# The reciprocal of the attention denominators on VectorE, in place of logarithm and exponential on ScalarE

**Profile.** How to read it: one execution, slowest core, us unless ns; L and a number is a source line. 1 busy time by engine, 2 the same in 40 slices (tenths; PEclk the granted TensorE clock), 3 DMA queues, 4 the chain that set the end, 5 groups by cost and what they waited for, 6 DMA issues and landing times.

```text
span 516.1 us, 11744 instructions; the slowest of 8 cores (509.9 to 516.1 us)
## 1 busy us (share of the span) xinstructions
PE 406.8 (79%) x4244; PEld 221.0 (43%) x4244; DVE 368.8 (71%) x509; ACT 358.7 (70%) x558; POOL 59.5 (12%) x76
## 2 busy tenths in 40 slices
PE   0025789868788985988898795488999999997994
PEld 0025334333333332433343333366777777643441
DVE  1486756496587798988899563796777778467676
ACT  3111398969878977767868868786788878655552
POOL 1021000000000000000000000043342544400000
PEclk9999999979979997999999876688999999998999
DMA  8999952050020291203620027055000000356885
GB/s 235 333 312 223 205 133 81 0 164 1 8 75 3 85 165 37 81 1 83 161 43 3 0 65 262 1 79 89 4 3 3 4 3 4 125 173 184 302 314 210
DMA packets 15784, 54.95 MB, mean 106 GB/s; under 512 B 1648, under 2 KB 3824, under 8 KB 14064
## 3 DMA queue, kind: packets, MB, share of 16 engines
q1 hardware_dynamic: 12960, 45.81, 27.7%
q0 software_dynamic: 2768, 8.39, 10.1%
HBM read 52.10 MB, written 10.49 MB: 121 GB/s over the span
## 4 chain that ended last, share of the span: by engine, by line
PE 40%; ACT 19%; DVE 17%; issue 11%; DMA 11%; POOL 1%; SPq 1%; DVEq 1%; ACTq 0%; POOLq 0%
DMA big<-x 11%; PE ps L654 10%; PE ps L692 9%; PE ps L622 7%; PE ps L530 5%; PE ps L511 4%; DVE big L1077 3%; PE ps L525 2%; ACT L776 2%; DVE big L1107 2%; ACT big L886 2%; DVE big L1109 2%; ACT big L776 2%; DVE big L1073 2%; ACT big L712 2%
## 5 line engine op out<-in xcount | busy, mean ns | idle before, releaser
L530 PE MATMUL ps<-big 128*128 128x512 bf16 x384 | 91.6, 389 | 9.3 <-DVE big L1109 9.2
L886 ACT ACTIVATE big<-ps 128x1024 bf16<-128x1024 f32 x76 | 75.3, 1017 | 13.2 <-PE ps L622 12.5
L1171 DVE TENSOR_TENSOR big<-big 128x1024 bf16<-128x1024 bf16 x76 | 67.4, 918 | 23.4 <-ACT big L886 22.6
L654 PE MATMUL ps<-big 128*64 128x32 bf16 (+2 forms) x1784 | 73.9, 245 | 1.9 <-issue 1.5
L511 PE MATMUL ps<-big 128*128 128x512 bf16 x256 | 65.2, 411 | 9.7 <-DVE big L1109 5.4
L622 PE MATMUL ps<-big 64*128 64x32 bf16 (+1 forms) x984 | 51.6, 251 | 14.0 <-ACT big L886 10.3
L530 PEld LDWEIGHTS ps<-big 128*128 128x128 bf16 x384 | 37.2, 100 | 54.5 <-issue 16.1
L692 PE MATMUL ps<-big 128*128 128x512 bf16 x256 | 57.7, 387 | 3.5 <-DVE big L1225 3.5
L654 PEld LDWEIGHTS ps<-big 128*64 128x64 bf16 x1784 | 53.3, 124 | 13.6 <-issue 10.0
L511 PEld LDWEIGHTS ps<-big 128*128 128x128 bf16 x256 | 25.2, 104 | 55.8 <-issue 34.1
L622 PEld LDWEIGHTS ps<-big 64*128 64x128 bf16 x984 | 35.4, 136 | 31.1 <-issue 30.4
(11 more groups left out here) (118 smaller groups left out, 626.0 us busy)
## 6 DMA issues: line engine op xcount, KB each, us to landing
big<-x SPq DMA_DIRECT2D x32, 512.0 KB, 6.6
big<-w_ada SPq DMA_DIRECT2D x8, 1024.0 KB, 19.9
out<-big SPq DMA_DIRECT2D x15, 512.0 KB, 3.4
big<-w_att POOLq DMA_DIRECT2D x4, 1024.0 KB, 14.2
big<-w_ada SPq DMA_DIRECT2D x8, 512.0 KB, 4.5
big<-vscr SPq DMA_DIRECT2D x2, 2048.0 KB, 10.2
big<-w_lru POOLq DMA_DIRECT2D x8, 256.0 KB, 28.0
vscr<-big SPq DMA_DIRECT2D x1, 2048.0 KB, 12.2
```

The costliest lines, as they stand in the source:

```text
L530: ins = pe.matmul(o, lhsT=hT[:, kc, i * 128:(i + 1) * 128], rhs=W_[:, kc, :], start=(kc == 0), stop=(kc == 7))
L654: ins = pe.matmul(of, lhsT=lh, rhs=rh, start=fresh[what, a], stop=False, skip_group_check=True)
L886: act.activation(out=Pt[pt], in_=view(ps[:, sb_ * 512:sb_ * 512 + 1], [[512, 2], [1, 512]]), func=AF.Exp, scale=0.125).then_inc(sem("a_e"), 1)
L1171: dve.tensor_tensor(out=pv, in0=pv, in1=mview, op=ALU.mult).then_inc(sem("v_p"), 1)
```

**Timings so far.**

- median of 3 runs: 518.08 us (517.38 to 524.78)
- the profiled execution: 517.62 us
- its span, slowest core (cores: 509.9 to 516.1): 516.1 us
- busy, TensorE matmul: 406.8 us (79%)
- busy, VectorE: 368.8 us (71%)
- busy, ScalarE: 358.7 us (70%)
- busy, GpSimd: 59.5 us (12%)

**Task.**

```python
for (w, d) in ((128, 1), (512, 4), (2048, 16)):      # windows, dilations
    p = jnp.exp(scores - m); denom = jnp.sum(p, -1)
    out = (p @ vc) / denom; lse = m + jnp.log(denom)
wts = jax.nn.softmax(jnp.stack(lses), axis=0)
att = jnp.einsum('pbhs,pbhsd->bhsd', wts, jnp.stack(outs))
yb = att * jax.nn.silu(gb)
yb = rms_norm(yb, norm_att[l])
mix = concatenate([ya, yb]) @ w_out[l]
x = x + gate * rms_norm(mix, norm_post[l])
```

**Change tried.** The logarithm and the exponential of `att_recip` leave ScalarE. VectorE computes the reciprocal itself, from the PSUM bank of the denominators, directly ahead of the multiply that uses it; both are done one item later in VectorE's list than the multiply was. One wait of TensorE names the new semaphore.

```diff
@@ lru_ss (TensorE)
-                    pe.wait_ge(sem("a_ld"), 3)
+                    pe.wait_ge(sem("v_ld"), 2)
@@ ScalarE
-            def att_recip(i):
-                c, j, kind = items[i]
-                if kind != 4:
-                    return
-                pair = c * 4 + j
-                par = pair % 2
-                act.wait_ge(sem("t_pv"), i + 1)
-                if pair >= 2:
-                    act.wait_ge(sem("v_tn"), pair - 1)
-                act.activation(out=LD[par], in_=bank(5 + 2 * par), func=AF.Ln).then_inc(sem("a_ld"), 1)
-                act.wait_ge(sem("a_ld"), 2 * pair + 1)
-                act.activation(out=LD[par], in_=LD[par], func=AF.Exp, scale=-1.0).then_inc(sem("a_ld"), 1)
@@ ScalarE, loop over items
-                if 3 <= t < NI + 3:
-                    att_recip(t - 3)
@@ att_norm (VectorE)
-                dve.wait_ge(sem("a_ld"), 2 * pair + 2)
+                dve.wait_ge(sem("t_pv"), i + 1)
+                dve.reciprocal(out=LD[par], in_=bank(5 + 2 * par)).then_inc(sem("v_ld"), 1)
+                dve.wait_ge(sem("v_ld"), pair + 1)
                 if pair >= 1:
                     dve.wait_ge(sem("p_yb"), pair)
                 dve.tensor_tensor(out=TN, in0=bank(4 + 2 * par), in1=LD[par], op=ALU.mult)...
@@ VectorE, loop over items
-                if 3 <= t < NI + 3:
-                    att_norm(t - 3)
+                if 4 <= t < NI + 4:
+                    att_norm(t - 4)
```

**Outcome.** New time over old: 1.0875, so slower.

The changed kernel takes 563.88 us (median of 4 runs, 558.52 to 566.75) against 518.29 us for the kernel before: a ratio of 1.0875, 95% interval 1.0839 to 1.0911, or 45 us more. The forecast was 556 us, between 536 and 573.

The account below looks back on a forecast made before the run. TensorE sets the attention's pace before; VectorE was to set the stage's end after the change. 518 us, plus 30 of reciprocals beyond VectorE's slack, plus 8 of waits and lower clock, gave about 556 us, between 536 and 573.

Parts of the forecast that it names:

- VectorE would become the engine that sets the pace: Attention stage, 330 to 450 us: 88.7 us busy plus 61 us of reciprocals makes VectorE end it at 150 us, not 120.
- VectorE's 31 us of slack in the attention: From 330 to 450 us, where all 16 head pairs are normalised, VectorE is busy 88.7 of 120 us.
- ScalarE's relief is worth little: Attention: two operations a pair leave ScalarE, 19.7 us in all, but ScalarE does not set the pace.
- the 516 us that the prediction gave for a reciprocal as cheap as the multiply: Opposing case, attention: reciprocal streams at 0.688 us, 11 us fit the slack, about 516 us; within 2% had chance 0.12.
- The price of the reciprocal: VectorE, attention: 512 elements per partition for each of 16 pairs, 3.8 us each (3 to 4.5), 61 us in all.
- waits of that loop, and a lower clock ... add some 8 us: Attention: reciprocals ahead of masks delay TensorE's value products, with five probability buffers between; idling lowers its clock; 8 us.

**Why the prediction was right in direction and range, and where its sum was off.**

**The main cause is the length of the reciprocal on VectorE, in its place ahead of the masks.** It takes 3.35 us for 512 elements, 53.5 us for the 16 pairs, where ScalarE's two operations took 1.23 us a pair. With a copy of the same elements in the same place, 0.68 us, the kernel took 526.3 us instead of 563.9: 38 of the 45 us went with it. A reciprocal that read SBUF in place of the PSUM bank still took 3.345 us.

**That VectorE would become the engine that sets the pace: right for the ordinary pair.** The prediction set VectorE's 31 us of slack in the attention against the new work. In an ordinary pair of the changed kernel VectorE has 8.94 us of work without a gap but 0.17 us, five masks, a reciprocal and a multiply, where the pair took 6 to 7.3 us before; TensorE falls from about 98% busy to about 80%. Such pairs took 8.94 us at the upper level of TensorE's clock too (granted 1.00), so the clock does not explain them. The slack shows in a bend: with the reciprocal of half the elements the kernel took 534.9 us, 15.6 more than before, of which the bare copy already cost 7; the second half cost 29 us for 26 us of work (22.8 us on core 4 alone).

**That ScalarE's relief is worth little: not contradicted, but not isolated.** The kernel with the copy has the relief and only 0.68 us a pair more on VectorE, and still took 7 us more than before. So the 516 us that the prediction gave for a reciprocal as cheap as the multiply would not have come in this order.

**The price of the reciprocal: too high by about an eighth.** The prediction took 3.8 us, out of a bracket of 3 to 4.5, whose upper part came from the 8 ns by which a one-element reciprocal exceeds a one-element copy. The measured slope is 6.25 ns per element (1.746 us for 256, 3.346 for 512). That 8 ns comes near it is luck: the one-element reciprocals alone range from 152 to 164 ns. The Trainium skill, page "VectorE: DVE Perf Modes", section "First, the fixed hardware budget", says that the reciprocal is an iterative divide with a repeat count of 8. Taken as eight cycles an element at the 0.96 GHz of that page's "Specifications" this would be an estimate of 4.27 us; the measured 3.35 us decides, and is six such cycles an element.

**The step that failed: "waits of that loop, and a lower clock ... add some 8 us".** This term was an allowance without a working. With the measured 53.5 us the same sum gives 88.7 + 53.5 = 142 us for the stretch of 120, and 518 + 22 + 8 = 548 us; 564 came. The remainder is 23 us and not 8. That the forecast of 556 us still lies near is in part luck: the reciprocals were put 8 us too high and the waits 15 us too low.

The sum lets VectorE's idle time be filled to the last before anything is lost. Over four successive pairs on core 4 VectorE was busy 23.0 of 30.6 us before and 37.8 of 41.3 us after. So 14.8 us of work came in, 13.4 of them reciprocals and the rest mostly longer masks, but of the 7.6 us of idle time only 4.1 were filled: the loss is 10.7 us, where 13.4 less 7.6 would be 5.8. The prediction did not price the place of the multiply. Three things were in it, and a fourth lies in the length of what stands ahead of the masks:

- The multiply comes one item later, and what it releases with it: with the copy in place of the reciprocal the kernel still took 7 us more, and TensorE's wait for GpSimd's squares went from 0.6 to 5.8 us. The later place was not run by itself.
- The multiply stands straight ahead of the masks, so GpSimd's two operations run beside them: masks that start while GpSimd runs take up to 1.64 us instead of 0.68. This was so in part before (mean over four pairs 0.92 us there, 1.04 after), but before VectorE had room for it. With GpSimd's operations cut to an eighth, on top of a later root-mean-square, the masks' mean fell from 1.02 to 0.72 us and the kernel was 8.1 us faster. The Trainium skill, page "SBUF — State Buffer", section "Who interferes with whom", states that a VectorE instruction with two SBUF inputs contends with a GpSimd instruction that reads SBUF, and that one with at most one SBUF input, outside the 2-port modes, does not. The traces agree on both: the mask products have two and go from 0.68 to 1.64 us; the reciprocal took 3.345 us with one SBUF input and GpSimd beside it, and 3.346 us from the PSUM bank without GpSimd.
- Every fourth pair VectorE waited up to 3.1 us for the root-mean-square, 8.4 us in all. Moving that one item later took only 1.6 us off core 4; the wait of TensorE for masks grew in its place.
- A longer block ahead of the masks costs time even where VectorE is not full. The half of the reciprocal, and the whole one with the root-mean-square later and GpSimd's operations cut, give VectorE nearly the same work in the same order, 31.4 and 31.7 us for four pairs. Reciprocal and multiply together are 2.6 us in the one and 4.2 in the other, and four pairs took 34.4 and 38.6 us. In the second VectorE idled 6.9 us. So VectorE's sum of work alone does not size the loss.

**What stays open.** The same reciprocals, behind the multiply in its old place, cost 20 us; ahead of the multiply, one item later, 45. On core 4 the two kernels differ by 19 us (535.5 against 554.9). Cutting GpSimd's operations took about 9 of these, and the later root-mean-square under 2; the rest was not separated. The block of reciprocal and multiply ahead of the masks and the later first multiply (339.0 instead of 332.3 us on core 4) are the candidates. What the clock costs outside the ordinary pairs was not isolated either; the mean granted clock from 345 us to the end of the attention was 0.85 on core 4 against 0.98 before, between the two levels, after TensorE began to idle.

**What to carry to other kernels.**

An operation moved to an engine with slack has to be priced at its real size first: a reciprocal of 512 elements is five times a copy of them, and a one-element instance of it says next to nothing. Then compare the work of the receiving engine within one round of the loop with the round's length. What goes over is paid nearly in full, but what fits is not free: half of each reciprocal, 28 us in a slack of 31, still cost 15.6 us. Try a long operation behind what releases other engines and not ahead of it: the same reciprocals cost less than half as much behind the multiply, where GpSimd's share of the work ran under them. In that run nobody read their result; a kernel that needs it would have to multiply later, which was not run.

**What the runs showed of the hardware.**

The reciprocal of VectorE took 0.947, 1.746 and 3.346 us for 128, 256 and 512 f32 elements, which is 6.25 ns an element and about 0.15 us for the instruction; for 512 it took the same from the bank and from SBUF. The copy out of the bank took 0.683 us for 512. Cutting the reciprocal in four costs 0.44 us more a pair, 7 us in all, where 1 to 2 us had been expected. A mask product took 2.4 times as long beside a GpSimd operation (1.642 against 0.679 us), while a reciprocal took no longer.
